# Last expert rows by one-hot products, modulation pieces moved into the router, SSD decay rows made during the projection, chunk scores one step ahead

### What is the reference?

```python
def ada_mod(cvec, w_ada, b_ada, n):
    m = jax.nn.silu(cvec) @ w_ada[:, :n * D_MODEL] + b_ada[:n * D_MODEL]
    return jnp.split(m, n, axis=-1)

def ssd_chunked(xs, dt, a, bm, cm, h0):
    ...
    a_cum = jnp.cumsum((dt * a).reshape(b, nc, SSD_CHUNK, nh), axis=2)
    ...
    seg = a_cum[:, :, :, None, :] - a_cum[:, :, None, :, :]
    decay_ls = jnp.exp(jnp.where(causal[None, None, :, :, None], seg, -jnp.inf))
    ...

def hier_moe(h, p):
    """Top-1 expert group, then top-2 SwiGLU experts inside it. (B, L, D) -> (B, L, D)."""
    ...
    comb = jnp.einsum("tk,tke->et", w_sel, jax.nn.one_hot(e_id, N_EXPERTS, dtype=jnp.float32))

    def expert(acc, ew):
        wg, wu, wd, cw = ew
        hid = jax.nn.silu(t @ wg) * (t @ wu)
        return acc + (cw[:, None] * (hid @ wd)).astype(acc.dtype), None
    ...

def second_block(...):
    for l in range(DEPTH_2):
        ...
        h_x = h_x + gt1 * mixer_output(u, gate, z, xs, bm, cm, dt, a, hf0, hb0, p, rows)
        h_x = h_x + gt2 * hier_moe(modulate(rms_norm(h_x, g_ffn[l]), sh2, sc2), p)
        ...
    return rms_norm(h_x, g_final).astype(x.dtype)
```

### Which lines change?

Four things are done.

1. The outputs of the last two expert slots of each layer are no longer stored and gathered. VectorE multiplies them by their rows' weight (and gate) as it takes them out of PSUM; TensorE multiplies them by one-hot matrices (row of slot against row of tile), two products for each half of each tile, and VectorE adds the result to the residual. Gathers of the other slots' outputs begin when the slot before these two is stored. Tables for it (one-hots, weights) are made by VectorE and small TensorE products while earlier experts run.
2. Of the 12 modulation pieces for layer 1, four are done in the input projection, four in the SSD scan and four in layer 0's router. Their weights go ahead of the first expert weights in the load queue, in the same buffers.
3. The decay rows of the first two SSD tiles are made during the projection, not at the start of the scan; the chunk scores of a tile are made one step ahead, in two buffers.
4. The combine is reordered: the first tiles are weighed before the last slot is done, GpSimd adds the weighed rows in layer 0, ScalarE and GpSimd finish the first three output tiles in layer 1, and two of the three groups of the next layer's norm are normed inside the combine. Layer 1's first projection weights are loaded as the last experts of layer 0 free buffers.

A path taken only when an expert gets more rows than its slots hold is changed with it; it is left out below.

```diff
         def ada_in2(l):
 
-            return ({0: 0, 1: 1, 2: 2, 3: 3}, {1: 4, 3: 5}) if l < LAYERS - 1 else ({}, {})
+            return {n: n for n in range(4)} if l < LAYERS - 1 else {}
 
         def ada_ssd(l):
 
-            return {n: 6 + n for n in range(6)} if l < LAYERS - 1 else {}
+            return {n: 4 + n for n in range(4)} if l < LAYERS - 1 else {}
...
             act_ln_square(l, 0)
+            root_at, out_at, rows_at = ((1, 3, (3, 4)), (0, 3, (1, 2)))[l]
             for n, t in enumerate(mts[l]):
...
-                if n == 1:
+                if n == root_at:
                     act_ln_root(l, 0)
-            act_ln_out(l, 0)
+                if n == out_at:
+                    act_ln_out(l, 0)
+                for j in range(2):
+                    if n == rows_at[j]:
+                        act_rows(l, inner(l)[j])
...
+            pe_chunk_scores(l, inner(l)[0])
             ready = None
             for n, t in steps:
                 if t in mts[l]:
-                    pe_inner(l, t)
+                    for u in next_inner(l, t):
+                        pe_chunk_scores(l, u)
+                    pe_exponents(l, t)
...
             act_tk(l)
-            for t in inner(l)[0:2]:
-                act_rows(l, t)
...
+        def pe_router_ada(l, n):
+            if l == LAYERS - 1:
+                return
+            if n > 8:
+                pe_ada_turn(l + 1, n - 1)
+            if n < NADA:
+                pe_ada_sum(l + 1, n)
...
                 i.then_inc(*fill("logit_sum", l, which))
+            pe_router_ada(l, 8)
             ps = claim("logits", l)
...
             pe_gate_rows(l, 40)
+            pe_router_ada(l, 9)
             ps = claim("ranks", l)
...
+            pe_router_ada(l, 10)
             for part_of, a, b in (("slots", 0, NE), ("extra_slots", NE, NSL)):
...
+                if part_of == "slots":
+                    pe_router_ada(l, 11)
+            pe_router_ada(l, 12)
...
+        def pe_row_weights(l):
+            r, n_2 = rv[l], 2 * len(mts[l])
+            hot32 = view(onehot_at, n_2, P)
+            ps = claim("row_w", l)
+            PE.wait_ge(*at("row_sel", l))
+            for n in range(n_2):
+                i = PE.matmul(ps[:, 0:2], hot32[:, n, :], r["row_sel"][:, n, :], start=n == 0, stop=n == n_2 - 1)
+            i.then_inc(*fill("row_w", l))
...
+        def pe_last_rows(l):
+
+            last = NE + EXTRA[l] - 2
+            halves = [(t, h) for t in inner(l) for h in range(2)]
+            PE.wait_ge(*at("onehot", l))
+            for x in range(len(halves) + 1):
+                if x < len(halves):
+                    t, h = halves[x]
+                    if x < 2:
+                        PE.wait_ge(*at("down", l, last, h, "drained"))
+                    PE.matmul(claim("last_rows", l, t, h)[:], onehot[0][:, t, :], yb[0][:, h * 512:(h + 1) * 512], start=True, stop=False)
+                if x:
+                    t, h = halves[x - 1]
+                    if x <= 2:
+                        PE.wait_ge(*at("down", l, last + 1, h, "drained"))
+                    PE.matmul(bank("last_rows", l, t, h)[:], onehot[1][:, t, :], yb[1][:, h * 512:(h + 1) * 512], start=False, stop=True).then_inc(*fill("last_rows", l, t, h))
...
         def pool_combine(l):
-            NSL = NE + EXTRA[l]
+            NSL, tiles = NE + EXTRA[l], inner(l)
             POOL.wait_ge(*at("place", l))
             for g in range(2):
-                POOL.wait_ge(*at("stored", l, NSL - 2 + g))
+                POOL.wait_ge(*at("stored", l, NSL - 4 + g))
+            for t in tiles[0:3]:
+                pool_collect(l, t)
+            for g in range(2):
                 POOL.wait_ge(*at("gxT", l, NSL - 2 + g, 1))
...
+            pool_collect(l, tiles[3])
+            if l < LAYERS - 1:
+                for n, t in enumerate(tiles):
+                    POOL.wait_ge(*at("gated", l, t))
+                    POOL.tensor_tensor(resid[:, t, :], resid[:, t, :], yg[yg_of(l, t, 0)], ALU.add).then_inc(*up("near_rows_added", "near", l, t))
+                    if n + YG // 2 < len(tiles):
+                        POOL.wait_ge(*at("near", l, t))
+                        pool_collect(l, tiles[n + YG // 2])
+            else:
+                for t in xt[:-1]:
+                    POOL.wait_ge(*at("row_scaled", t))
+                    POOL.tensor_tensor(yo[t], yo[t], bc[:, B_GF:B_GF + D], ALU.mult).then_inc(*up("rows_finished_pool", "row_out", t))
...
+        def dve_last_rows(l, t):
+            DVE.wait_ge(*at("near", l, t))
+            for h in range(2):
+                x = resid[:, t, h * 512:(h + 1) * 512]
+                DVE.wait_ge(*at("last_rows", l, t, h))
+                DVE.tensor_tensor(x, x, bank("last_rows", l, t, h)[:], ALU.add).then_inc(*drain("last_rows", l, t, h))
+            ev.found["combined", l, t] = ev.found["last_rows", l, t, 1, "drained"]
...
-            SP.wait_ge(*at(*last_ydiag(l)))
+            freed = [last_ydiag(l), last_ydiag(l), ("out2", l, 0, mts[l][-1]), ("out2", l, 1, mts[l][-1])]
+            if l < LAYERS - 1:
+                for n in range(8, NADA):
+                    SP.wait_ge(*at(*freed[n - 8]))
+                    sp_load(ada_slot[l + 1, n], ins["w_ada_2"][l + 1][:, n * 512:(n + 1) * 512], 512, "ada", l + 1, n)
+                    freed[n - 8] = ("ada_sum", l + 1, n)
+            SP.wait_ge(*at(*freed[0]))
             load_gu(0, None)
+            SP.wait_ge(*at(*freed[1]))
             load_dn(0, None)
             load_dn(1, None)
             for s in (1, 2):
-                SP.wait_ge(*at("out2", l, s - 1, mts[l][-1]))
+                SP.wait_ge(*at(*freed[s + 1]))
                 load_gu(s, None)
```

More of the change, by code:

```diff
@@ L1465, in dve_back_state, with dve_chunk_scores @@
                 ev.found["h", l, 1, m + 1] = ev.found["state", l, t, 1, "drained"]
+        def dve_chunk_scores(l, t):
+            j = inner(l).index(t) % 2
+            DVE.wait_ge(*at("bc", l, t))
+            for d, keep in ((0, C_LE), (1, C_GE)):
+                i = DVE.tensor_tensor(sm[j][:, d, :, :], bank("bc", l, t)[:, 0:2 * P].rearrange("p (g l) -> p g l", l=P),
+                                      cst(keep).unsqueeze(1).to_broadcast([P, 2, P]), ALU.mult)
+            i.then_inc(*drain("bc", l, t))
         def dve_ssd(l):
@@ L1471, in dve_ssd @@
             i.then_inc(*up("state_weights_ready", "ex", l))
+            for m in range(len(full[l])):
+                DVE.wait_ge(*at("conv", l, m))
+            dve_chunk_scores(l, inner(l)[0])
             ready = None
@@ L1474, in dve_ssd @@
                 if t in mts[l]:
[L1475 to L1479, removed]
+                    for u in next_inner(l, t):
+                        dve_chunk_scores(l, u)
                     j = inner(l).index(t) % 2
@@ L1807, in act_router @@
             act_gate_rows(l, 40)
+            for n in range(9, NADA):
+                act_router_ada(l, n)
         def dve_first_max(r, src, mx, oh, n_t):
@@ new lines, in dve_places @@
+            i.then_inc(*up("row_tables_ready", "row_sel", l))
+        onehot_at = lgT_at + D
+        onehot = [view(onehot_at + j * TOK, NT, P) for j in range(2)]
+        assert onehot_at + 2 * TOK <= 53200
+        row_gain = [view(ex_at + (2 + j) * D, D) for j in range(2)]
+        def pe_row_weights(l):
+            r, n_2 = rv[l], 2 * len(mts[l])
+            hot32 = view(onehot_at, n_2, P)
+            ps = claim("row_w", l)
[3 more added lines that the diff above has]
+            i.then_inc(*fill("row_w", l))
@@ new lines, in dve_row_tokens @@
+        def dve_row_tokens(l):
+            r, n_t, last = rv[l], len(mts[l]), NE + EXTRA[l] - 2
+            DVE.wait_ge(*at("row_w", l))
+            DVE.tensor_copy(r["row_w"], bank("row_w", l)[:, 0:2]).then_inc(*drain("row_w", l))
+            v_step(DVE.tensor_copy(r["tokf"], r["tabi"][:, last:last + 2]))
+            DVE.tensor_scalar(r["of_ctx"], r["tokf"], float(SEQ), None, ALU.is_ge)
+            tiles = const[:, C_TOK:C_TOK + 2 * n_t].rearrange("p (t j) -> p j t", j=2)[:, 1:2, :]
+            v_step(DVE.scalar_tensor_tensor(r["tilef"], tiles.to_broadcast([P, 2, n_t]), -float(P), r["tokf"].unsqueeze(2).to_broadcast([P, 2, n_t]), ALU.mult, ALU.add))
+            for j in range(2):
+                i = DVE.tensor_tensor(onehot[j][:, 0:n_t, :], const[:, C_IO:C_IO + P].unsqueeze(1).to_broadcast([P, n_t, P]),
+                                      r["tilef"][:, j, :].unsqueeze(2).to_broadcast([P, n_t, P]), ALU.is_equal)
+            i.then_inc(*up("row_tables_ready", "onehot", l))
@@ new lines, in dve_row_gain @@
+        def dve_row_gain(l, j):
+            r, g = rv[l], row_gain[j]
+            DVE.wait_ge(*at("row_w", l, "drained"))
+            if len(full[l]) == 2:
+                v_step(DVE.tensor_tensor(g, gates[:, 1, :], gates[:, 0, :], ALU.subtract))
+                v_step(DVE.scalar_tensor_tensor(g, g, r["of_ctx"][:, j:j + 1], gates[:, 0, :], ALU.mult, ALU.add))
```

(113 more changed lines are left out.)

198 lines of the change are left out of this document (120 added, 78 removed).

### Where does the old version spend its time?

How to read it: one execution, slowest core, us unless ns; L and a number is a source line. 1 busy time by engine, 2 the same in 40 slices (tenths; PEclk the granted TensorE clock), 3 DMA queues, 4 the chain that set the end, 5 groups by cost and what they waited for, 6 DMA issues and landing times.

```text
span 1716.8 us, 15468 instructions
## 1 busy us (share of the span) xinstructions
PE 1522.2 (89%) x5530; PEld 817.3 (48%) x5530; DVE 787.9 (46%) x1667; ACT 414.6 (24%) x970; POOL 199.9 (12%) x257
## 2 busy tenths in 40 slices
PE   5999999999999988999589999629999889599991
PEld 2446455446555445654344444224554654344440
DVE  2332255225996854623633322176946452423224
ACT  3122355231012356431200000052013821100001
POOL 2221000010000013211111110120000412111102
PEclk9999999999999998999789999859999899699996
DMA  7658300221114314602269999551102021399974
GB/s 279 200 178 313 123 1 1 77 99 49 61 65 155 112 49 147 235 11 74 98 237 361 360 360 346 195 202 49 49 0 85 14 98 62 129 316 363 362 274 173
DMA packets 159274, 273.07 MB, mean 159 GB/s; under 512 B 12869, under 2 KB 88277, under 8 KB 159189
## 3 DMA queue, kind: packets, MB, share of 16 engines
q1 hardware_dynamic: 143492, 217.30, 36.6%
q0 software_dynamic: 8064, 29.36, 4.7%
q10 hardware_dynamic: 7632, 25.31, 3.7%
HBM read 245.74 MB, written 26.21 MB: 158 GB/s over the span
## 4 chain that ended last, share of the span: by engine, by line
PE 80%; DVE 7%; ACT 6%; issue 3%; DMA 3%; POOL 1%; POOLq 0%; DVEq 0%; SPq 0%; ACTq 0%
PE psum L874 17%; PE psum L1984 14%; PE psum L371 14%; PE psum L2000 7%; PE psum L1640 6%; PE psum L630 4%; PE psum L288 2%; PE psum L1975 2%; ACT arena L1343 2%; PE psum L1613 1%; DMA arena<-expert_out,arena 1%; PE psum L614 1%; PE psum L299 1%; PE psum L592 1%; PE psum L1295 1%
## 5 line engine op out<-in xcount | busy, mean ns | idle before, releaser
L874 PE MATMUL psum<-arena 128*128 128x512 f32 (+1 forms) x864 | 297.9, 506 | 0.0
L371 PE MATMUL psum<-arena 128*128 128x512 f32 (+1 forms) x608 | 254.3, 574 | 2.3 <-DVE arena L684 1.2
L1984 PE MATMUL psum<-arena 128*128 128x512 f32 x576 | 251.7, 595 | 0.0
L874 PEld LDWEIGHTS psum<-arena 128*128 128x128 f32 x864 | 163.6, 190 | 134.5 <-issue 125.8
L371 PEld LDWEIGHTS psum<-arena 128*128 128x128 f32 x608 | 113.4, 190 | 135.9 <-issue 133.0
L1984 PEld LDWEIGHTS psum<-arena 128*128 128x128 f32 x576 | 110.2, 192 | 137.6 <-issue 137.6
L2000 PE MATMUL psum<-arena 128*128 128x512 f32 x288 | 131.0, 597 | 4.1 <-issue 3.0
L2024 ACT ACTIVATE arena<-psum 128x256 f32<-128x256 f32 x36 | 13.8, 384 | 421.6 <-PE psum L1984 421.6
L1640 PE MATMUL psum<-arena 128*128 128x512 f32 x256 | 111.6, 593 | 2.9 <-DVE arena L1562 2.0
L1059 DVE SCALAR_TENSOR_TENSOR arena<-arena 128x512 f32<-128x512 f32 x120 | 90.2, 752 | 4.3
L2000 PEld LDWEIGHTS psum<-arena 128*128 128x128 f32 x288 | 51.8, 190 | 59.9 <-issue 59.9
(11 more groups left out here) (308 smaller groups left out, 1885.6 us busy)
## 6 DMA issues: line engine op xcount, KB each, us to landing
arena<-in_w_ada SPq DMA_DIRECT2D x24, 2048.0 KB, 8.0
arena<-in_w_gate SPq DMA_DIRECT2D x36, 1024.0 KB, 6.0
arena<-in_w_up SPq DMA_DIRECT2D x36, 1024.0 KB, 9.7
arena<-in_w_down SPq DMA_DIRECT2D x36, 1024.0 KB, 10.8
arena<-in_w_in SPq DMA_DIRECT2D x16, 2048.0 KB, 8.7
expert_out<-arena ACTq DMA_DIRECT2D x36, 512.0 KB, 7.6
arena<-in_w_out SPq DMA_DIRECT2D x6, 2048.0 KB, 7.6
tokens<-arena ACTq DMA_DIRECT2D x10, 512.0 KB, 5.2
```

What stands on the lines that cost most here:

```text
L371: i = PE.matmul(ps[:, 0:width], xT[:, k, t * P:(t + 1) * P], w[:, k, cols:cols + width], start=k == 0, stop=k == KC - 1)
L874: i = PE.matmul(ps[:, 0:n], w[:, k, f * P:(f + 1) * P], hT[:, k, ts[0] * P:ts[0] * P + n], start=k == 0, stop=k == KC - 1)
L1984: i = PE.matmul(ps[:], gxT[s % 2][:, k, :], w_gu[s % 3][:, k, :], start=k == 0, stop=k == KC - 1)
```

### What were the times without the change?

| | before |
|---|---|
| time, median of 3 runs | 1716.57 us (1715.79 to 1719.47) |
| profiled execution: time, span | 1718.16 us, 1716.8 us |
| TensorE busy | 1522.2 us (89%) |
| VectorE busy | 787.9 us (46%) |
| ScalarE busy | 414.6 us (24%) |
| GpSimd busy | 199.9 us (12%) |
| chain that ended last | PE 80%, DVE 7%, ACT 6%, issue 3%, DMA 3%, POOL 1% |

### What did the forecast say?

TensorE, busy 89% of the span, was taken to bound the kernel except at seams. End -10, between layers -14, scans -20 and costs +11 sum to -33 us, predicting 1685 us, range 1670 to 1702.

### What happened to the run time?

Run time went down by 2.7%.

The changed kernel takes 1672.3 us, median of 4 runs (1672.07 to 1674.8), where the kernel before took 1716.63 us in the same comparison (1715.79 to 1719.47): a ratio of 0.9734, 95% interval 0.9722 to 0.9746. That is 44 us faster; the forecast was 32 us faster, with 1685 us as the likeliest time.

A forecast was written before the change was run, and what follows sets the result against it.

The forecast's parts named there:

- The scans: Projection and scan of both layers: 12 us saved in layer 0 and 8 us in layer 1, capped by TensorE's idle time.
- The decay rows: Start of a scan: ScalarE's 9 us of decay rows, two pieces like the 4.53, leave it.
- The modulation pieces: Four pieces, some 2.7 us each with turning, leave stretches where TensorE is nearly full for the router, where it idles.
- Between the layers: Layer 0's last down product to layer 1's projection: last tile combined at about 1127 instead of 1139.6; 14 us saved.
- The end: After the last down product: one-hot products some 14 us, then sums, norm and store some 9 us; about 10 us saved.
- The costs: Router pieces delay its chain about 4 us, row weights add some 4 us of TensorE, VectorE's tables stall experts about 3.
- The way to end slower: First expert weights, loaded after the router's pieces, starve the experts: 15 us of stalls, about 1722 us; slower 0.03.

The follow-up runs named there:

- run 7: Not a label of a run: in "the end of the run 7 us less", the stretch after the last down product gave 3.0 us for a forecast 10.

### Why was the prediction right, and where its terms were not?

The direction and the range (1670 to 1702 us) held, and the likeliest time was 13 us too slow. That it was no further off is in part luck: the scans gave 14.5 us more than forecast, and the end of the run 7 us less. The main cause of the 44 us is the work around the two SSD scans: from layer 0's first normalisation sum to its out projection the kernel took 211.9 us for 234.4, and in layer 1 from the projection to the out projection 244.0 us for 256.0, 34.5 us together. With decay rows, chunk scores and modulation pieces all put back as before, 30.2 us of these came back and the kernel took 1704.0 us.

- **The scans, forecast -20 us, measured -34.5: the step that failed.** I took 12 us in layer 0 and 8 us in layer 1, "as TensorE's idle time there caps it". Idle time did fall by only 7.3 us in layer 0 and 7.1 us in layer 1, but the cap left out two things. The work of the four pieces that left layer 0's stretch, 10.6 us, is busy time and not idle time. And TensorE had done part of its work at the lower of its clock levels, 1.2 GHz, after it had waited: in layer 1's scan the same 367 products took 97.6 us for 102.5 once it waited less, with the granted clock at 0.95 for 0.91, and in layer 0 the products other than the pieces took 4.6 us less. Here a wait cost what TensorE idled and the slow products behind it.
- **The chunk scores had no term at all.** I priced the decay rows and the pieces and left the scores out. With the scores put back into their own step alone, the two stretches got 11.3 us longer and the kernel took 1685.6 us (a ratio to the kernel before of 0.9820, for 0.9734). The scores are short, but ScalarE's scaling of them waited for VectorE's masking: 11.3 us in the four steps of layer 1, where the masking came behind VectorE's other work, and 6.3 us in one step of layer 0. One step ahead, these waits were gone, and the chain of layer 1's scan stayed on TensorE for most of its length.
- **The decay rows were seen rightly.** The forecast named ScalarE's 9 us of rows at the start of a scan. Put back alone, they stood in the chain for 9.0 us again in layer 1, and the two stretches got 11.0 us longer (7.0 and 4.0). In layer 0 they left the start of the scan but not the chain: they moved under TensorE's products of the projection, and its wait for ScalarE before the scan's products was 1.34 us, for 5.44 with the rows put back.
- **The modulation pieces were worth less than their work.** Four of 2.64 us left layer 0's stretch. Put back alone, they made it 6.3 us longer and the out projection with the router 2.9 us shorter: 3.4 us net. The times alone don't tell this run from the changed kernel; the stretches do, for layer 0's is 211.8 to 211.9 us in three traces that differ from the changed kernel in later stages or not at all.
- **Between the layers, forecast -14 us, measured -14.2, with other parts.** The last tile was combined 28.7 us after the last down product, where I had 25.8 (1127 - 1101.2) and the kernel before 38.4. From there to the projection it took 11.7 us for 16.1. Four of the twelve gathers there were issued only after the last down product (1088.3 to 1095.8 us), but no wait for a gather stands in the chain.
- **The end, forecast -10 us, measured -3.0.** The sixteen one-hot products took 13.7 us after the last down product, as forecast (14). What followed took 16.6 us for a forecast 9, since I priced VectorE's operations at 1.28 us each. Two of them took 3.46 and 3.17 us, while GpSimd multiplied rows by the gain; with GpSimd's multiplications left out they took 1.28 us and what follows the last down product was 25.7 us for 30.3. And VectorE waited 2.73 us in its order for the first tile's square root, behind a table load of 1.28 us on ScalarE; no run here tried that wait.
- **The costs, forecast +11 us, measured +6.2** (1.9 + 4.2 - 1.1 + 1.2, the two routers and the two expert stages). Layer 0's router cost 1.9 us for 4. The row weights' products took 2.57 and 1.68 us (forecast 4 together). VectorE's tables, for which I took 3 us, stalled nothing; but in layer 0 the products behind the row weights took 15.54 us for 13.73.
- **The way to end slower** was that the experts would starve for weights loaded after the router's pieces. They did not: the first two slots' gate and up products took 14.50 us (14.66 before), and the later pairs 13.73 us in both kernels, but for the one behind the row weights.

What stays open: the 4.4 us of the two stretches that none of the three parts explains were put down to the small reorderings by what is left over, and no run took them alone. Nor was the one-hot product tried against the store and gather by itself; its gain between the layers is read from the two traces.

### What carries over to other kernels?

Look, in a chain that hops between engines step after step, at its shortest links too: a short masking on VectorE kept ScalarE waiting in step after step, and making the scores one step early was worth as much (11.3 us) as taking 9 us of work off the head of the scan (11.0 us). When a gap of TensorE is closed, count the idle time and also the products behind it that ran at the lower clock. Work that is given to GpSimd to relieve VectorE on the same on-chip memory should be priced with what it does to VectorE's operations beside it. Six additions given to GpSimd between the layers gained nothing (40.3 us, for 39.3 with them on VectorE), and three multiplications at the end cost 4.5 us; on VectorE they would take 3.8 us, by an estimate from 1.28 us each.

### What did the runs show of the hardware that I had not expected?

**VectorE's operations on two inputs in the on-chip memory were held up for nearly all the time that GpSimd worked beside them.** Such an operation, 128x1024, took 1.28 us alone and 2.81 to 3.46 us beside a GpSimd operation of 2.34 to 2.37 us: each time it grew by its overlap with GpSimd's, less 0.2 us (the one of 3.46 us by 2.18, with an overlap of 2.34). Additions with one input in PSUM kept their length beside GpSimd (two in 1.28 us from 1106.34 us, GpSimd's from 1106.50), while a scaling of one input in the on-chip memory took 1.68 us for 0.75. When GpSimd's operations were left out or given to VectorE, all were at 1.28 us again. The Trainium skill, page "SBUF — State Buffer", section "Who interferes with whom", says that a VectorE instruction with two inputs in this memory contends with a GpSimd instruction that reads it; the trace agrees, with 3.46 us for 1.28 beside a GpSimd operation that reads two inputs there.

**TensorE's clock fell behind a short run of narrow products, in the middle of a full stream.** In layer 0 the weights of the last slots' rows are made by 12 products of only two columns (24 records in the trace), and TensorE had been busy for 0.93 or more of each microsecond from 912 to 920. The timeline of the changed kernel:

```profile
920.82 2.74 PE L2037 MATMUL psum<-arena 128*128 128x2 f32 x24
```

Busy time in stretches of 1 us around them, for the changed kernel (length, PE, PEld, DVE, ACT, POOL busy, granted clock, DMA share, GB/s):

```profile
922.00:923.00 1.00, 1.00 (x11) 1.00 (x11) 0.00 (x0) 0.00 (x0) 0.00 (x0) 1.00 1.06 438
...
924.00:925.00 1.00, 1.00 (x3) 0.48 (x2) 0.97 (x3) 0.00 (x0) 0.00 (x0) 0.51 1.03 422
...
928.00:929.00 1.00, 1.00 (x3) 0.38 (x2) 0.00 (x0) 0.00 (x0) 0.00 (x0) 1.00 1.01 418
```

Behind them the granted clock is 0.50 (1.2 GHz) from about 924 to 927.5 us, and the pair of gate and up products there took 15.54 us for 13.73. The six other traces of the changed kernel and its variants show the same 15.54 us at this place. In layer 1, where the row weights are 16 records and took 1.68 us, the granted clock stayed at 1.00 and the pair behind took 13.84 us, again the same in all the traces. So the 12 products of layer 0 cost 2.6 us, and another 1.8 us followed behind them. That the narrow products are what lowered the clock is read from this order alone; no run left them out or moved them.
